# Gate products of four merge blocks between the last head pair's steps, and one decay product per head

## The chip, the cores and the metric

The kernel runs on one core of one Trainium2 chip. The metric is the device time of one execution in microseconds (us), taken as the median of several runs. A core has five engines with instruction queues of their own, which meet only through semaphores: TensorE (PE in the profile; its weight loads are PEld), VectorE (DVE), ScalarE (ACT), GpSimd (POOL) and the sync engine (SP), which here issues the large loads.

## The reference

Two decoder layers on 512 tokens of width 1024, all in fp32. A layer adds a gated mixer of three attention branches and then a feed-forward part of retrieved experts:

```python
h = h + hybrid_mixer(rms_norm(h, norm1_g[l]), ...)
h = h + peer_ffn(rms_norm(h, norm2_g[l]), ...)

def hybrid_mixer(xn, ...):
    proj = einsum('bsd,dc->bsc', xn, w_in)     # q, k, v of branches A, B, C; forget logits; gate logits
    oa, ob, oc = (dilated mixture, forgetting attention, sliding window)
    gates = sigmoid(gate_logits.reshape(b, s, 3, D_MODEL) + b_gate)
    merged = gates[:, :, 0] * (oa @ w_br_a) + gates[:, :, 1] * (ob @ w_br_b) + gates[:, :, 2] * (oc @ w_br_c)
    return merged @ w_out
```

In branch B the logits get a decay: the running sum of the log sigmoid of the forget logits at the query minus that at the key.

## The kernel before

Weights arrive as one stream of 1 MB chunks of 128 x 2048 numbers. The sync engine loads chunk after chunk into two raw buffers (`load_raw`, L345); ScalarE copies a chunk into a high part of reduced precision (`split_hi`, L469), VectorE takes the difference as a low part (`split_lo`, L770), and TensorE multiplies with three matmuls per pair of operands, high x high, low x high and high x low (`product`, L1202 to L1204). Chunks use the two buffers in turn: chunk c can be split when chunk c-2 has been used (`w_used`), and be loaded when chunk c-2 has been split (`lo_done`). `ahead` splits the next chunk while one is in use.

A layer's mixer runs so. The first projection is followed by three head pairs, `attention(hp, last)`, each with 12 steps: four 128-query tiles of each branch. In a step w, two heads at a time, TensorE makes the logits (L1307, for branch B also the decay, L1312 and L1313), VectorE adds the mask and takes the maxima (L897 to L905), ScalarE takes exponentials (L556), VectorE scales the rows by their sums (`scaled`, L917), TensorE transposes them (`turn`, L1325), ScalarE copies them out of PSUM (L569), and TensorE multiplies them with the values (`values`, L1344). After each branch ScalarE and VectorE split the outputs (L586, L821).

The order of the work is written out by hand. A middle pair (the first two of a layer) has `slot(i)` calls between its steps, in which TensorE makes the next pair's projection, 64 groups of three matmuls in PSUM banks 4 to 7; it uses banks 0 and 1 for logits, bank 2 for turned rows and bank 3 for outputs. The last pair has no such work. It uses banks 4 and 5 as a second set for logits, 6 for the second head's turned rows and 7 for every second output, and its calls stand in another order:

```python
for w in range(NW):
    if last and w + 2 < NW:
        logits(w + 2)
    if not last and w >= 1:
        values(w - 1)
    turn(w, 0)
    slot(PRE_SLOTS + 2 * w)
    turn(w, 1)
```

Then comes the merge: 24 blocks M (8 column blocks x 3 branches), each with one chunk that holds the gate weights (8 groups) and the branch weights (3 groups) of a block. TensorE makes the gate product in bank 4 or 5 and the branch product in bank 6 or 7; after both ScalarE takes the sigmoid (L600), VectorE multiplies and adds up (L956, L959), and a third branch's sum is split for the output projection (L604, L963), whose matmuls follow.

Of the kernel before, what the change touches and what calls it, by code (L numbers as in the profile page):

```python
# [20 lines left out]
ALU = mybir.AluOpType  # L21
# [35 lines left out]
M_BLOCKS = 4  # L57
# [3 lines left out]
F_ROWS = 32 * (HP - 1) + 2  # L61
# [6 lines left out]


def logits_bank(w, hh, last):  # L70
    return hh + (4 if last and w % 2 else 0)


def turn_bank(hh, last):
    return 6 if last and hh else 2


def o_bank(g, last):
    return 7 if last and g % 2 else 3


# [94 lines left out]

def blocks(br, qi):

    return list(range(max(0, qi - 1) if br == 2 else 0, qi + 1))


def build(nc, a, out):
# [4 lines left out]
    with ExitStack() as ctx:  # L187
# [3 lines left out]
        def sem(name):  # L191
# [16 lines left out]
        bforget = sb("bforget_sb", [F_ROWS, DEPTH])  # L208
# [20 lines left out]
        cum_h, cum_l = sb("cum_h", [F_ROWS, T], F32R, heads), sb("cum_l", [F_ROWS, T], F32R, heads)  # L229
# [71 lines left out]
        sig_done, gated, acc_link, mg_hi_done, mg_lo_done, out_ps = (  # L301
            sem(n) for n in ("sig_done", "gated", "acc_link", "mg_hi_done", "mg_lo_done", "out_ps"))
# [161 lines left out]
        def _(act):  # L464
# [38 lines left out]
            for l in range(DEPTH):  # L503
# [38 lines left out]
                act.activation(cum_h[:], fg[:, 1], ACT.Copy).then_inc(cum_hi, 1)  # L542

                def attention(hp, last):
# [4 lines left out]
                    for w in range(NW + 1):  # L549
# [11 lines left out]
                        if w >= NT + 1 and (w - NT - 1) % NT == 0:  # L561
                            o_hi_split(b, hp, (w - NT - 1) // NT, last)
                        for hh in range(2 if w > 0 else 0):
# [5 lines left out]
                            act.activation(pT[:, hh, 0:nk], ps[turn_bank(hh, last)][:, 0:nk], ACT.Copy).then_inc(pt_done, 1)  # L569
# [7 lines left out]
                    o_hi_split(b, hp, NG - 1, last)  # L577

                def tasks(hp, w, last):
                    if w in SPLIT_HI_AT and not last:  # L580
                        c = SPLIT_HI_AT[w]
                        ahead(lp + KV_CHUNKS // 2 + (hp + 1) * (PROJ_CHUNKS // 2) + c // 2, c % 2)

                def o_hi_split(b, hp, g, last):
                    act.wait_ge(pv_done, NW * b + NT * g + NT + 1)
                    act.activation(oT_hi[:, bass.ds(hp * 3 + STEPS[NT * g][0], 1), :].rearrange("p o t -> p (o t)"),  # L586
                                   ps[o_bank(g, last)][:], ACT.Copy).then_inc(o_hi, 1)
# [4 lines left out]

                for j in range(NK // M_BLOCKS):
                    for m in range(3 * M_BLOCKS):
                        p, s, M = lp + P_MRG + 3 * M_BLOCKS // 2 * j + m // 2, m % 2, l * C_MRG + 3 * M_BLOCKS * j + m
                        cb, br = M_BLOCKS * j + m // 3, m % 3
                        ahead(p, s)
                        act.wait_ge(w_used, 2 * p + s + 1 + CR)
                        act.wait_ge(gated, M + 1)
                        act.activation(gates[:, s], ps[4 + s][:], ACT.Sigmoid,  # L600
                                       bias=bgate[:, l, bass.ds(cb * 3 + br, 1)]).then_inc(sig_done, 1)
                        if br == 2:
                            act.wait_ge(acc_link, 2 * (l * NK + cb) + 2)
                            act.activation(mg_hi[:, cb], acc[:], ACT.Copy).then_inc(mg_hi_done, 1)  # L604
# [161 lines left out]
        def _(dve):  # L766
# [51 lines left out]
            def o_split_lo(b, hp, g, last):  # L818
                o = bass.ds(hp * 3 + STEPS[NT * g][0], 1)
                dve.wait_ge(o_hi, NG * b + g + 1)  # L820
                dve.tensor_tensor(oT_lo[:, o, :].rearrange("p o t -> p (o t)"), ps[o_bank(g, last)][:],  # L821
# [5 lines left out]
            for l in range(DEPTH):  # L827
# [50 lines left out]
                def attention(hp, last):  # L878
# [7 lines left out]
                    def maxima(w):  # L886
# [5 lines left out]
                        for hh in range(2):  # L892
# [4 lines left out]
                            dve.tensor_tensor_reduce(lg[:, w % 2, hh, 0:nk], ps[logits_bank(w, hh, last)][:, 0:nk], m, SCALE, -3e38,  # L897
# [22 lines left out]
                    for w in range(NW):  # L920
                        maxima(w)
                        if w in SPLIT_LO_AT and not last:
                            c = SPLIT_LO_AT[w]
                            ahead(lp + KV_CHUNKS // 2 + (hp + 1) * (PROJ_CHUNKS // 2) + c // 2, c % 2)
# [9 lines left out]
                        if w >= NT + 1 and (w - NT - 1) % NT == 0:  # L934
                            o_split_lo(b, hp, (w - NT - 1) // NT, last)
                    if last:
                        scaled(NW - 1)
                    o_split_lo(b, hp, NG - 1, last)
# [5 lines left out]
                dve.tensor_tensor(cum_l[:], fg[:, 1], cum_h[:].bitcast(F32), ALU.subtract).then_inc(cum_lo, 1)  # L944
# [3 lines left out]

                for j in range(NK // M_BLOCKS):
                    for m in range(3 * M_BLOCKS):  # L950
                        p, s, M = lp + P_MRG + 3 * M_BLOCKS // 2 * j + m // 2, m % 2, l * C_MRG + 3 * M_BLOCKS * j + m
                        cb, br = M_BLOCKS * j + m // 3, m % 3
                        ahead(p, s)
                        dve.wait_ge(sig_done, M + 1)
                        dst = acc if br == 0 else part
                        dve.tensor_tensor(dst[:], gates[:, s], ps[6 + s][:], ALU.mult).then_inc(gated, 1)  # L956
                        dve.wait_ge(gated, M + 1 + CR)
# [684 lines left out]
```

## Time and profile before

| what | us |
|---|---|
| median of 3 runs | 3478.31 |
| lowest and highest run | 3473.88, 3479.82 |
| the profiled execution, its own time | 3471.4 |
| its span, first to last instruction | 3469.6 |

Times in rows are us from the start of the span. "Busy" counts an engine's instructions while they run; matmuls are pipelined, so neighbours overlap and the distance of two starts says what one costs. What stands in brackets behind a row is how long the engine had been idle and who released it. The granted clock (PEclk) is a share of TensorE's full 2.4 GHz.

### The profile page before, as it was taken

Reading aid. Unit: us, or ns where it says so; the run is one execution under the profiler, and the core shown is the slowest. Engines: PE = TensorE matmul, PEld = TensorE weight load, DVE = VectorE, ACT = ScalarE, POOL = GpSimd, SP = SyncE. Lnnn points to the kernel's source line nnn. Section 1 sums busy time; section 2 is a strip of 40 time slices with the busy share of each in tenths; the row PEclk is TensorE's granted clock in tenths of the full one; section 3 lists DMA queues with packets and bytes.
Section 4 is the critical chain, followed back from the end, with each engine's and each line's share of the span. In section 5 each row is a group of like instructions: output and inputs, shape, how many; then the busy total and the mean of one; then the engine's idle time right before and its main releaser. Section 6 shows DMA issues by size and latency. Waiting matters only on the chain.

```text
span 3469.6 us, 52713 instructions
## 1 busy us (share of the span) xinstructions
PE 3392.4 (98%) x18344; PEld 2950.2 (85%) x18344; DVE 2635.9 (76%) x4954; ACT 1586.1 (46%) x2443; POOL 1098.8 (32%) x681
## 2 busy tenths in 40 slices
PE   7999999999999999999999899999999999999998
PEld 6767878999999988777777688789999998887877
DVE  5564448999997688888865544399999977888887
ACT  4553332457775333333345533334577753333333
POOL 0000003773333354444200000147633333544442
PEclk9999999999999999999999999999999999999999
DMA  3113422569999999999721033225799999999996
GB/s 149 61 37 109 146 103 86 181 232 373 365 373 387 367 381 372 375 371 378 287 98 62 25 134 133 104 76 199 262 371 368 366 390 367 381 371 372 378 375 247
DMA packets 226922, 885.90 MB, mean 255 GB/s; under 512 B 20752, under 2 KB 70304, under 8 KB 178000
## 3 DMA queue, kind: packets, MB, share of 16 engines
q1 hardware_dynamic: 121136, 478.99, 37.5%
q0 software_dynamic: 83648, 304.09, 23.3%
q10 hardware_dynamic: 21984, 100.94, 7.2%
q8 instruction: 76, 1.25, 0.1%
q14 instruction: 78, 0.64, 0.1%
HBM read 781.17 MB, written 102.76 MB: 255 GB/s over the span
## 4 chain that ended last, share of the span: by engine, by line
PE 82%; DVE 9%; issue 3%; DMA 3%; ACT 3%; ACTq 0%; DVEq 0%; SPq 0%
PE bank L1202 18%; PE bank L1203 18%; PE bank L1204 18%; PE bank L1522 18%; PE bank L1486 5%; DMA raw<-in_stream 3%; DVE h L1103 3%; DVE lo L770 2%; PE bank L1325 1%; PE bank L1344 1%; PE bank L1307 1%; DVE act_in L1154 1%; ACT w_hi L733 1%; ACT hi L469 1%; PE bank L1435 1%
## 5 line engine op out<-in xcount | busy, mean ns | idle before, releaser
L1202 PE MATMUL bank<-xT_hi,hi 128*128 128x352 f32 (+1 forms) x2688 | 924.0, 344 | 2.1 <-DVE xT_lo L815 1.7
L1203 PE MATMUL bank<-xT_lo,hi 128*128 128x352 f32 (+1 forms) x2688 | 910.6, 339 | 0.0
L1204 PE MATMUL bank<-xT_hi,lo 128*128 128x352 f32 (+1 forms) x2688 | 909.4, 338 | 0.0
L770 DVE TENSOR_TENSOR lo<-raw,hi 128x2048 fp32r<-128x2048 f32 x304 | 696.3, 2291 | 260.9 <-ACT hi L469 259.9
L469 ACT ACTIVATE hi<-raw 128x2048 fp32r<-128x2048 f32 x324 | 620.1, 1914 | 362.4 <-PE bank L1522 198.3
L1522 PE MATMUL bank<-hi,w_hi 128*128 128x512 f32 x1536 | 611.6, 398 | 5.5 <-DVE w_lo L1156 4.9
L1522 PE MATMUL bank<-hi,w_lo 128*128 128x512 f32 x1536 | 608.9, 396 | 0.0
L1522 PE MATMUL bank<-lo,w_hi 128*128 128x512 f32 x1536 | 608.8, 396 | 0.0
L458 POOL DMA_INDIRECT rows<-in_v_rows,ids x256 | 391.0, 1527 | 454.9 <-DVE h L1103 369.4
L1202 PEld LDWEIGHTS bank<-xT_hi,hi 128*128 128x128 f32 x2688 | 505.5, 188 | 30.0 <-DVE xT_lo L815 2.2
L1204 PEld LDWEIGHTS bank<-xT_hi,lo 128*128 128x128 f32 x2688 | 505.3, 188 | 26.1
L1203 PEld LDWEIGHTS bank<-xT_lo,hi 128*128 128x128 f32 x2688 | 505.8, 188 | 24.9
L458 POOL DMA_INDIRECT rows<-in_u_rows,ids x256 | 322.5, 1260 | 541.1 <-DVE act_row L1100 453.8
L1522 PEld LDWEIGHTS bank<-hi,w_hi 128*128 128x128 f32 x1536 | 289.2, 188 | 84.7 <-DVE w_lo L1156 15.4
L1522 PEld LDWEIGHTS bank<-hi,w_lo 128*128 128x128 f32 x1536 | 289.3, 188 | 70.5
L1522 PEld LDWEIGHTS bank<-lo,w_hi 128*128 128x128 f32 x1536 | 289.4, 188 | 69.3
L1103 DVE SCALAR_TENSOR_TENSOR h<-rows,w_row,h 128x1024 f32<-128x1024 f32 x256 | 328.3, 1283 | 16.6
L733 ACT ACTIVATE w_hi<-act_in 128x768 fp32r<-128x768 f32 x128 | 108.3, 846 | 475.9 <-DVE act_in L1154 475.9
L1100 DVE CUSTOM_DVE_ANT_0 rows<-rows,x_row 128x1024 f32<-128x1024 f32 x256 | 300.4, 1220 | 0.1
L1156 DVE TENSOR_TENSOR w_lo<-act_in,w_hi 128x768 fp32r<-128x768 f32 x128 | 122.7, 959 | 126.5 <-ACT w_hi L733 126.5
L446 POOL TENSOR_TENSOR lo<-raw,hi 128x1024 fp32r<-128x1024 f32 x64 | 203.3, 3193 | 42.8 <-ACT hi L665 42.7
L1137 DVE TENSOR_SCALAR onehot<-iota_sb,idx1T,gT 128x128 f32<-128x128 f32 x768 | 202.9, 358 | 0.0
(211 smaller groups left out, 4343.2 us busy)
## 6 DMA issues: line engine op xcount, KB each, us to landing
raw<-in_stream SPq DMA_DIRECT2D x356, 1024.0 KB, 6.5
act_d<-act_s ACTq DMA_DIRECT2D x128, 384.0 KB, 6.6
gate_d<-gate_s ACTq DMA_DIRECT2D x24, 2048.0 KB, 11.2
act_in<-act_d SPq DMA_DIRECT2D x128, 384.0 KB, 7.1
gate_in<-gate_d SPq DMA_DIRECT2D x28, 1536.0 KB, 13.9
gate_in<-gate_d SPq DMA_DIRECT2D x16, 384.0 KB, 12.3
rows<-in_u_rows,ids POOLq DMA_INDIRECT x256, 8.3
rows<-in_v_rows,ids POOLq DMA_INDIRECT x256, 8.9
```

The costliest lines, as they stand in the source:

```text
L446: pool.tensor_tensor(lo[s][:, half], raw[s][:, half], hi[s][:, half].bitcast(F32), ALU.subtract).then_inc(lo_done if i else lo0_done, 1)
L458: pool.indirect_dma_start(rows[:, N % NR], None, a["u_rows" if n < E + P else "v_rows"], bass.IndirectOffsetOnAxis(which, 0)).then_inc(row ...
L469: act.activation(hi[s][:], raw[s][:], ACT.Copy).then_inc(hi_done, 1)
L770: dve.tensor_tensor(lo[s][:], raw[s][:], hi[s][:].bitcast(F32), ALU.subtract).then_inc(lo_done, 1)
L1100: last = dve.tensor_tensor_reduce(row, row, x_row[:], 1.0, 0.0, ALU.mult, ALU.add, act_row[:, k])
L1103: last = dve.scalar_tensor_tensor(out=h[:, ROWED], in0=row, scalar=w_row[:, k], in1=h[:, ROWED], op0=ALU.mult, op1=ALU.add)
L1137: last = dve.tensor_scalar(o[:, r, 0], iota[:], idx1T[:, t], gT[:, t], ALU.is_equal, ALU.mult)
L1202: pe.matmul(dst, a_[0], b_[0], start=first, stop=False)
L1203: pe.matmul(dst, a_[0], b_[1], start=False, stop=False)
L1204: return pe.matmul(dst, a_[1], b_[0], start=False, stop=last)
L1486: last = pe.matmul(ps[4 + slot][:, tile(r)], o[:, 1], o[:, 0], start=True, stop=True)
L1522: last = pe.matmul(ps[2 * tt + nh][:], wp[:, s, i, tile(tt)], v[vp][:, 2 * i + nh], start=False, stop=False)
```

## The change

- Each last pair now has slots too. In 27 slots (26 between the steps and one behind the last) TensorE makes the gate products of merge blocks 0 to 3, 32 groups of three matmuls of 512 columns, in banks 4 to 7, where the sums stay until the merge. Three groups stand in each of the first two slots, 5 in the last, and 21 are spread over the other 24. The second sets of banks and the other order of the last pair are gone; it runs as the middle pairs do, but with `logits(w + 2)` between the first head's turn and the first slot.
- The stream is laid out anew at the start of the merge: two chunks with the gate weights of two blocks each, two chunks with the branch weights of two blocks each, then a chunk per block as before. The number of chunks stays 24. Chunk 1 is split at steps 0 and 1 of the last pair, chunk 2 at steps 7 and 8.
- In the merge, blocks 0 to 3 have branch products only. From block 4 on the gate product goes to one of four banks and signals ahead of the branch product (`gate_ps`), and the branch products use banks 0 and 1. The output projection's banks are numbered accordingly.
- The forget logits are made twice, in four rows a pair. The running sum is kept in one tile, high part in two rows and low part in the other two, so that the decay of a head is one matmul of four rows and not two of two. Each projection matmul has 454 columns instead of 452.

```diff
-PROJ_CHUNKS, PROJ_PARTS, PROJ_COLS = 4, 2, 452
-F_COL, QA_COL, VA_COL = 0, HEADS, HEADS + 5 * P
+PROJ_CHUNKS, PROJ_PARTS, PROJ_COLS = 4, 2, 454
+F_COL, QA_COL, VA_COL = 0, 2 * HEADS, 2 * HEADS + 5 * P
+EARLY, EARLY_CHUNKS = 4, 2
...
+TURN_BANK, O_BANK, GATE_BANK = 2, 3, 4
+OUT_BANK = (2, 3, 0, 1), (4, 5, 6, 7)
...
+EARLY_GROUPS, EARLY_FIRST, EARLY_LAST = EARLY * NK, 3, 5
+LAST_HI_AT, LAST_LO_AT = {0: 0, 7: 1}, {1: 0, 8: 1}
...
+def early_groups(i):
+    if i <= PRE_SLOTS:
+        return EARLY_FIRST * i
+    spread = EARLY_GROUPS - EARLY_FIRST * PRE_SLOTS - EARLY_LAST
+    return EARLY_GROUPS if i > SLOTS else EARLY_FIRST * PRE_SLOTS + spread * (i - PRE_SLOTS) // (SLOTS - PRE_SLOTS)
+
+def merge_chunk(M):
+    return EARLY_CHUNKS + M // 2 if M < EARLY else M
...
 # ScalarE, merge
+                for M in range(C_MRG):
+                    c, cb, br = merge_chunk(M), M // 3, M % 3
+                    if M >= EARLY or M % 2 == 0:
+                        ahead(lp + P_MRG + c // 2, c % 2)
+                    if M < EARLY:
+                        act.wait_ge(w_used, 2 * (lp + P_MRG) + M // 2 + 1 + CR)
+                    else:
+                        act.wait_ge(gate_ps, l * (C_MRG - EARLY) + M - EARLY + 1)
+                    act.wait_ge(gated, l * C_MRG + M + 1)
+                    act.activation(gates[:, M % 2], ps[GATE_BANK + M % 4][:], ACT.Sigmoid,
+                                   bias=bgate[:, l, M:M + 1]).then_inc(sig_done, 1)
...
 # VectorE
-                dve.tensor_tensor(cum_l[:], fg[:, 1], cum_h[:].bitcast(F32), ALU.subtract).then_inc(cum_lo, 1)
+                dve.scalar_tensor_tensor(out=cum[:], in0=cum[:].bitcast(F32), scalar=bforget[:, DEPTH:DEPTH + 1], in1=fg[:, 1],
+                                         op0=ALU.mult, op1=ALU.add).then_inc(cum_lo, 1)
...
+                    dve.wait_ge(sig_done, l * C_MRG + M + 1)
+                    if M < EARLY and M % 2 == 0:
+                        dve.wait_ge(br_ps, l * (EARLY // 2) + M // 2 + 1)
+                    else:
+                        dve.wait_ge(w_used, 2 * (lp + P_MRG) + c + 1 + CR)
...
 # TensorE
+                def gate_groups(first, end, b):
+                    for g in range(first, end):
+                        M, k, c = g // NK, g % NK, g // (2 * NK)
+                        if g % (2 * NK) == 0:
+                            take(lp + P_MRG, c)
+                        if k == 0:
+                            bank_free(b, M)
+                        last = product(ps[GATE_BANK + M][:], at(chunk(c, P, 2 * NK), M % 2 * NK + k), at(xT, k), k == 0, k == NK - 1)
+                        if g % (2 * NK) == 2 * NK - 1:
+                            last.then_inc(w_used, 1)
...
-                            pe.matmul(dst[hh], select[of, hh], cum_h[of, keys], start=False, stop=False)
-                            pe.matmul(dst[hh], select[of, hh], cum_l[of, keys], start=False, stop=True).then_inc(s_ps, 1)
+                            pe.matmul(dst[hh], select[of, hh], cum[of, keys], start=False, stop=True).then_inc(s_ps, 1)
...
                     for w in range(NW):
+                        if w >= 1:
+                            values(w - 1)
+                        turn(w, 0)
                         if last and w + 2 < NW:
                             logits(w + 2)
-                        if not last and w >= 1:
-                            values(w - 1)
-                        turn(w, 0)
                         slot(PRE_SLOTS + 2 * w)
                         turn(w, 1)
-                        if last and w >= 1:
-                            values(w - 1)
...
                     values(NW - 1)
+                    if last:
+                        slot(SLOTS)
...
+                    if M < EARLY:
+                        w, first = chunk(s, P, 2 * HP), M % 2 * HP
+                    else:
+                        w, first = chunk(s, P, NK + HP), NK
+                        pe.wait_ge(sig_done, l * C_MRG + M - 3)
                         for k in range(NK):
-                            product(ps[4 + s][:], at(w, k), at(xT, k), k == 0, k == NK - 1)
+                            last = product(ps[GATE_BANK + M % 4][:], at(w, k), at(xT, k), k == 0, k == NK - 1)
+                        last.then_inc(gate_ps, 1)
+                    pe.wait_ge(gated, l * C_MRG + M + 1)
...
+                        last = product(ps[M % 2][:], at(w, first + k), at((oT_hi, oT_lo), k * 3 + br), k == 0, k == HP - 1)
```

## Rows read from the trace of the kernel before

**Rows 1.** The page: parts one and four, each one line.
```profile
PE 3392.4 (98%) x18344; PEld 2950.2 (85%) x18344; DVE 2635.9 (76%) x4954; ACT 1586.1 (46%) x2443; POOL 1098.8 (32%) x681
...
PE 82%; DVE 9%; issue 3%; DMA 3%; ACT 3%; ACTq 0%; DVEq 0%; SPq 0%
```
**Rows 2.** Stretches: second middle pair, last pair (first, second layer), first layer's merge.
```profile
core 0: us, PE busy (x) PEld busy (x) DVE busy (x) ACT busy (x) POOL busy (x), PEclk, DMA share, GB/s
153.50:225.50 72.00, 71.31 (x444) 54.31 (x442) 42.29 (x126) 38.57 (x95) 1.04 (x1) 1.00 0.16 59
225.50:272.25 46.75, 35.19 (x252) 22.92 (x250) 26.09 (x110) 25.44 (x82) 1.04 (x1) 0.89 0.00 1
1948.20:1995.95 47.75, 36.43 (x252) 23.83 (x250) 26.07 (x110) 25.43 (x82) 1.04 (x1) 0.86 0.00 1
272.25:454.50 182.25, 182.25 (x794) 148.85 (x793) 86.76 (x70) 65.51 (x56) 0.00 (x0) 1.00 0.39 135
```
**Rows 3.** Groups of TensorE, last pair: busy, mean ns, idle before and releasers.
```profile
L1325 PE MATMUL bank<-ident_sb,lg 128*128 128x128 f32 x54 | 10.9, 336 | 10.0 <-DVE lg L917 8.9 <-ACT pT L569 1.1
```
**Rows 4.** Stretches of the last pair, columns as in rows 2.
```profile
244.20:246.80 2.60, 0.05 (x2) 0.00 (x0) 2.37 (x11) 1.11 (x6) 0.00 (x0) 1.00 0.00 0
248.20:253.20 5.00, 4.44 (x25) 2.95 (x24) 2.87 (x17) 3.06 (x13) 0.00 (x0) 0.66 0.00 0
263.20:270.20 7.00, 6.04 (x34) 4.58 (x34) 1.34 (x4) 1.98 (x7) 0.00 (x0) 0.52 0.00 0
```
**Rows 5.** Timeline of TensorE, last pair: start, length, instructions merged in a row.
```profile
239.06 1.09 PE L1325 MATMUL bank<-ident_sb,lg 128*128 128x128 f32 x8 [0.42 <-ACT pT L569]
...
266.54 1.97 PE L1325 MATMUL bank<-ident_sb,lg 128*128 128x128 f32 x8 [0.65 <-ACT pT L569]
```
**Rows 6.** Timeline of ScalarE and VectorE at the start of the merge.
```profile
272.87 1.91 ACT L469 ACTIVATE hi<-raw 128x2048 fp32r<-128x2048 f32 x1
...
274.79 1.28 ACT L600 ACT_TABLE_LOAD   x1
274.81 2.29 DVE L770 TENSOR_TENSOR lo<-raw,hi 128x2048 fp32r<-128x2048 f32 x1 [1.11 <-ACT hi L469]
...
280.14 0.69 ACT L600 ACTIVATE gates<-bank,bgate_sb 128x512 f32<-128x512 f32 x1 [4.06 <-PE bank L1204]
...
280.86 0.69 DVE L956 TENSOR_TENSOR acc<-gates,bank 128x512 f32<-128x512 f32 x1 [3.76 <-ACT gates L600]
```
**Rows 7.** The page, part six: one load, KB and us to landing.
```profile
raw<-in_stream SPq DMA_DIRECT2D x356, 1024.0 KB, 6.5
```
**Rows 8.** Timeline of ScalarE behind the output projection.
```profile
490.50 1.28 ACT L490 ACT_TABLE_LOAD   x1
491.79 0.20 ACT L490 ACTIVATE rms<-eps 128x1 f32<-128x1 f32 x1
```
**Rows 9.** Timeline of TensorE, last pair: logits of a four-block step.
```profile
257.30 1.13 PE L1307 MATMUL bank<-kT,qT 64*128 64x512 f32 x4
```
**Rows 10.** Timeline of TensorE, middle pair: two neighbours of a slot.
```profile
193.51 0.36 PE L1202 MATMUL bank<-hi,xT_hi 128*128 128x452 f32 x1
...
193.71 0.37 PE L1203 MATMUL bank<-lo,xT_hi 128*128 128x452 f32 x1
```
**Rows 11.** Timeline of ScalarE, last pair: both heads' turned rows copied.
```profile
265.99 0.87 ACT L569 ACTIVATE pT<-bank 128x384 f32<-128x384 f32 x2 [1.80 <-PE bank L1344]
```
**Rows 12.** Timeline of TensorE, last pair: neighbouring decay matmuls of two steps.
```profile
255.91 0.33 PE L1312 MATMUL bank<-cum_h,select_sb 2*128 2x384 f32 x1
...
256.08 0.33 PE L1313 MATMUL bank<-cum_l,select_sb 2*128 2x384 f32 x1
...
258.70 0.39 PE L1313 MATMUL bank<-cum_l,select_sb 2*128 2x512 f32 x1
...
258.93 0.39 PE L1312 MATMUL bank<-cum_h,select_sb 2*128 2x512 f32 x1
```

More of the change, by code:

```diff
@@ L591, in _ @@
                 attention(HP - 1, True)
[L593 to L604, printed above, removed]
+                for M in range(C_MRG):
[9 more added lines that the diff above has]
+                                   bias=bgate[:, l, M:M + 1]).then_inc(sig_done, 1)
+                    if br == 2:
+                        act.wait_ge(acc_link, 2 * (l * NK + cb) + 2)
+                        act.activation(mg_hi[:, cb], acc[:], ACT.Copy).then_inc(mg_hi_done, 1)
                 for n in range(C_OUT):
@@ L921, in attention @@
                         maxima(w)
-                        if w in SPLIT_LO_AT and not last:
-                            c = SPLIT_LO_AT[w]
+                        at = LAST_LO_AT if last else SPLIT_LO_AT
+                        if w in at:
+                            c = at[w]
                             ahead(lp + KV_CHUNKS // 2 + (hp + 1) * (PROJ_CHUNKS // 2) + c // 2, c % 2)
@@ L975, in _ @@
                         hv = h[:, tt, r * T:(r + 1) * T]
-                        last = dve.tensor_tensor(hv, hv, ps[4 * r + tt][:], ALU.add)
+                        last = dve.tensor_tensor(hv, hv, ps[OUT_BANK[r][tt]][:], ALU.add)
                         if r == OUT_PARTS - 1:
@@ L1303, in logits @@
                             pe.wait_ge(cum_lo, l + 1)
-                        dst = [ps[logits_bank(w, hh, last)][:, 0:len(bl) * P] for hh in range(2)]
+                        dst = [ps[hh][:, 0:len(bl) * P] for hh in range(2)]
                         for hh in range(2):
@@ L1343, in values @@
                                     v = v_ab[:, kb, br * P + hh * DH:br * P + hh * DH + DH]
-                                done = pe.matmul(ps[o_bank(w // NT, last)][of, tile(qi)], v, pT[:, hh, tile(n)],
+                                done = pe.matmul(ps[O_BANK][of, tile(qi)], v, pT[:, hh, tile(n)],
                                                  start=n == 0, stop=n == len(bl) - 1)
@@ L1371, in attention @@
                     values(NW - 1)
+                    if last:
+                        slot(SLOTS)
                 proj_groups(0, 0, 3 * PROJ_GROUPS // 4)
@@ L1377, in _ @@
                     for tt in range(NT):
-                        last = pe.matmul(ps[F_BANK][32 * hp:32 * hp + 2, tile(tt)],
-                                         proj[:, tt, F_COL + 2 * hp:F_COL + 2 * hp + 2], ident[:], start=True, stop=True)
+                        last = pe.matmul(ps[F_BANK][32 * hp:32 * hp + 4, tile(tt)],
+                                         proj[:, tt, F_COL + 4 * hp:F_COL + 4 * hp + 4], ident[:], start=True, stop=True)
                 last.then_inc(f_ps, 1)
@@ L1409, in _ @@
                                 pe.wait_ge(mg_lo_done, NK * l + k + 1)
-                            last = product(ps[n // 2 * 4 + tt][:], at((mg_hi, mg_lo), k, tile(tt)), at(w, i), k == 0, k == NK - 1)
+                            last = product(ps[OUT_BANK[n // 2][tt]][:], at((mg_hi, mg_lo), k, tile(tt)), at(w, i), k == 0, k == NK - 1)
                         if s == 1 and tt < NT - 1:
@@ L1601, in layout @@
         br = np.stack([w_br_a[l], w_br_b[l], w_br_c[l]]).reshape(3, HP, P, NK, P).transpose(3, 0, 2, 1, 4)
-        both = np.concatenate([gate, br], axis=3)
-        stream[n:n + C_MRG, :, :(NK + HP) * P] = both.reshape(C_MRG, P, -1)
+        gate, br = gate.reshape(C_MRG, P, NK * P), br.reshape(C_MRG, P, HP * P)
+        for M in range(0, EARLY, 2):
+            stream[n + M // 2] = np.concatenate([gate[M], gate[M + 1]], axis=1)
+            stream[n + merge_chunk(M), :, :2 * HP * P] = np.concatenate([br[M], br[M + 1]], axis=1)
+        for M in range(EARLY, C_MRG):
+            stream[n + M, :, :(NK + HP) * P] = np.concatenate([gate[M], br[M]], axis=1)
         n += C_MRG
@@ L1612, in layout @@
     norms = np.stack([norm1_g, norm2_g], axis=1).reshape(2 * depth, NK, P)
+    forget = np.zeros((HP, 32, depth + 1), np.float32)
+    forget[:, 0:4, :depth] = np.tile(b_forget.reshape(depth, HP, 2).transpose(1, 2, 0), (1, 2, 1))
+    forget[:, 2:4, depth] = -1.0
+    forget = forget.reshape(32 * HP, depth + 1)[:F_ROWS]
     out = {
```

125 lines of the change are left out of this document (55 added, 70 removed).

## The prediction

> **What bounds the kernel now.** I read the page's first and fourth parts first: TensorE is busy for 98% of the span and makes up 82% of the chain that ended last [rows 1]. A busy TensorE is not a bound by itself, so I then cut one layer into its stages with the table of busy time by stretch [rows 2]. Three stages matter. A middle head pair takes 72.0 us, the last head pair 46.75 us in the first layer and 47.75 us in the second, and the 24 merge blocks 182.25 us. In the merge TensorE has no idle time at all, at full clock: 24 blocks x 33 matmuls = 792, so 182.25 / 792 = 0.230 us a matmul and 7.59 us a block. In the middle pair it idles for 0.7 us. In the last pair it idles for 11.6 of 46.75 us, and the granted clock is 0.89 on the mean (0.86 in the second layer). The groups of that stretch say what it waits for: its transposes stood 10.0 us, 8.9 of them behind VectorE's scaling of the softmax rows [rows 3]. So the last pair is a loop TensorE, VectorE, ScalarE, and not matmul work. There is room in it; the question is how much of the moved work fits.
>
> The clock tells of a second loss there. After an idle stretch of 2.6 us the next 5 us were granted 0.66, and the 7 us from 263.2 were granted 0.52 [rows 4], that is, largely the 1.2 GHz level and not the 2.4 GHz one. The same eight transposes took 1.09 us before and 1.97 us then [rows 5].
>
> **The change, part by part, for one layer.**
>
> *Merge.* Four blocks lose their gate products: 4 x 24 x 0.230 = 22.1 us. Five of the 32 groups (of three matmuls) run behind the last step, so 5 x 0.69 = 3.45 us come back at once. The rest, 27 groups or 18.6 us, goes into the pair. At the start of the merge something new is late. Weight chunk 3 (branch weights of blocks 2 and 3) can be split only when chunk 1 is used up, which is the end of the tail, 3.45 us after the last step. ScalarE then needs 1.91 us for its high part, VectorE 2.29 us for the low part [rows 6]; ScalarE goes on with the table load of 1.28 us and the first sigmoid of 0.69 us, and VectorE multiplies (0.69 us) only after its split. With about 0.3 us from a matmul's end to the next engine: 3.75, 5.66 (high part), 7.97 (low part), 8.66 (first product gated), and block 2 needs its output bank free. TensorE has by then done the tail and two branch products of 9 x 0.230 = 2.07 us each: 7.6 us. So it stands some 1.2 us. Block 3's bank is free at about 9.4, before block 2 ends at 10.8. Chunk 4 (high part from 8.2, low part to 12.4) is ready before block 3 ends at 12.9. Chunk 5 is loaded when raw buffer 1 comes free at 8.0, lands 6.5 us later [rows 7], and is split by 19, before block 4 ends at 20.5. From block 4 on each block is the old 7.59 us. The bounds of this wait are 0 and 9.6 us (two further waits of one split, 1.91 + 2.29, each); I take 1.2, the walk above. The merge gains 22.1 - 3.45 - 1.2 = 17.4 us.
>
> The Trainium skill ("ScalarE: Activation LUTs", section "What ACT_TABLE_LOAD costs") adds a drain of about 1.38 us to each table load, which would speak against this change: by it the wait at block 2 would be some 2.3 us and the two layers 2.2 us longer in sum. The trace does not agree: behind another table load, at 490.50, the next activation starts 0.01 us after its 1.28 us are over [rows 8].
>
> *The last pair.* What happens to its 46.75 us, term by term:
> - The clock. If the gate groups fill the gaps, the share below full clock goes: 0.11 x 46.75 = 5.1 us, leaving 41.6. Bounds 0 and 5.1; I take 5.1, since the middle pair, with groups in the same places, is granted 1.00 [rows 2].
> - The order and the banks. Four banks now hold gate sums, so the pair has one set of logits banks and one bank for the turned rows, as the middle pairs do. The logits of step w+2 come after the first transposes of step w instead of before them, and VectorE's next maxima wait for both. Ten such logits: one head's transposes are 2.25 blocks on the mean (27 blocks over 12 steps) at 1.09 / 8 = 0.14, and one head's logits are 2.25 x 1.13 / 8 [rows 5, 9]: 0.31 + 0.32 = 0.63 us a step, 6.3 us in all. Bounds 0 and 6.3; I take 5.5, as a part stands beside waits that are there now.
> - The two splits that now stand in the pair (steps 0 and 1, 7 and 8). VectorE is in the loop and is held 2 x 2.29 = 4.6 us; ScalarE's 2 x 1.91 run ahead of these and are counted at nothing (they cost 3.8 if their cover goes). Bounds 0 and 8.4; I take 4.6. Queued behind each low part are the scaled rows of the step before, and TensorE's turn waits for those. The loads that go with them meet a DMA share of 0.00 [rows 2], and the sync engine's queue holds only these loads, in the same order.
> - The gate work itself, 18.6 us. How much of a slot is hidden is read from the middle pair, which has the same order: its 64 groups of three matmuls at 0.20 us [rows 10] are 39.2 us, the loop without them would be 41.6 + 5.5 = 47.1, together 86.3, and it takes 72.0. So 14.3 us over 25 slots, 0.57 us a slot, are hidden: about the copy of one half out of the single turned bank (0.87 / 2 [rows 11]) and the hand-over. Of the new slots 21 hold one group of 0.69 us: 21 x 0.12 = 2.5 us show. The first two hold 6 groups, 4.14 - 1.14 = 3.0 us, half of which I put behind VectorE's first split. I take 4.0; the bounds are 0 and 18.6.
>
> The pair becomes 41.6 + 5.5 + 4.6 + 4.0 = 55.7 us. The lower end is the middle pair with its groups exchanged and everything as well hidden: 72.0 - 39.2 + 18.6 - 1.3 (decay, below) = 50.1. It grows by 9.0 us in the first layer (from 46.75) and 7.9 in the second (from 47.75).
>
> *Net of the two:* 17.4 - 9.0 = 8.4 and 17.4 - 7.9 = 9.5, together 17.9 us.
>
> *One decay product per head.* Two matmuls of 2 rows become one of 4. Starts lie 0.23 us apart at 512 columns and 0.17 at 384 [rows 12]; I put 0.115 on the two smaller forms. A pair loses 2 x (0.115 + 0.115 + 0.17 + 0.23) = 1.26 us. In the four middle pairs, where TensorE idles for 1%, that is 5.0 us. In the last pairs, where VectorE leads, I put it at nothing (bound 1.3 each). A two-row matmul of 512 columns takes the 0.23 us of a 128-row one in the merge [rows 2, 12], so a four-row product is taken as a two-row one.
>
> *The rest.* Each projection matmul has two columns more (454 for 452): 1,152 matmuls x 2 / 2.4 GHz = 1.0 us more. The forget logits' transposes take 4 stationary columns instead of 2 and the subtraction becomes one multiply-add of the same shape: nothing. "Gates signal ahead of branch products": sigmoid then runs beside the branch product, but TensorE waits for nothing in the merge today, so nothing, and the block's critical engine stays TensorE. The output projection's new bank order waits for the last gated products only at its third row tile, 5 us after they are issued: nothing. What covers all of these is the gapless matmul stream.
>
> **Sum:** 17.9 + 5.0 - 1.0 = 21.9 us less. The profiled execution took 3471.4 us, 1.8 around its span; minus 21.9 it would be 3449.5. The three runs' median is 3478.3, 6.9 above the profiled one, and a new measurement is a median of runs: 3456.4, which I forecast. About 0.2%, 7 us, is what a measurement of this kernel can tell from no change.
>
> **The rivals.**
> - *All hidden* (0.14). The pair takes 50.1. For it: the slots are less than half as long as the middle pair's. Against it: VectorE's two splits are in the loop. Gain 17.4 - 3.4 + 17.4 - 2.3 + 4.0 = 33.1: 3445.2.
> - *The clock stays down* (0.10). TensorE still waits at VectorE's splits and at the long steps, and the pair goes on being granted 0.89. Against it: the middle pairs. The pair takes 60.8, gain 3.3 + 4.4 + 4.0 = 11.7: 3466.6. The Trainium skill ("TensorE: Matmul & The Clock Gate", section "HAM oscillation") names idle gaps between bursts of matmuls as what brings the slow level back; by that rule, the dense slots should keep the fast one, and the rows on the idle stretch and the clock after it agree with it [rows 4].
> - *The start of the merge is bound by the splits* (0.09). Blocks 0 to 3 need only 2.07 us of TensorE each, while every chunk needs 4.2 us of ScalarE and VectorE after its buffer is released. Two more waits of one whole split cost 8.4 us a layer: the change then does not do what it says, gain 5.1, 3473.2, within 0.2%. Against it: the walk above, with 0.5 us to spare at chunk 4.
> - *The gate work is not hidden* (0.09), the other side. TensorE works in order; if the turned rows and copies are ready whenever a slot begins, the whole 18.6 us show instead of 4.0. The pair takes 70.3, the layers lose 6.2 and 5.1 us, the decay gives 4.0 back: 3485.6. It decides from a pair of some 66.7 us. For it: the single turned bank ties the two halves of a step together. Against it: 8.9 us of waiting behind VectorE are there today, and the new order adds to them.
> - *The forecast* (0.58): a pair of 53 to 60 us.
>
> **Numbers.** Faster by over 0.2%: 0.58 + 0.14 + 0.10 = 0.82; within 0.2%: 0.09; slower: 0.09. The range goes from 3443 (all hidden, with room for the medians' scatter) to 3474 (the start of the merge) and leaves out the last rival and the extremes of the first.
>
> **What would show it.** In the profile after: the last pair between its first transposes and its last values product at 53 to 60 us with the granted clock at 0.97 or more; 792 - 96 = 696 matmuls left in the merge and no idle time from block 4 on; one wait of 1 to 2 us at block 2 behind VectorE; middle pairs of 70.7 to 71 us. Wrong would be a pair above 66 us, a clock below 0.9 in it, or waits at blocks 3 to 5.

## The result

| | us |
|---|---|
| median after, 5 runs | 3460.95 (3457.89 to 3467.01) |
| median before, the same 5 rounds | 3478.31 (3473.88 to 3479.82) |
| ratio after to before | 0.9945, 95% interval 0.9933 to 0.9957 |
| the profiled execution after, its own time | 3459.45 |
| its span | 3457.7 |

The kernel became 17.4 us faster by the medians (15 to 23 by the interval), where 21.9 were forecast. The two profiled spans differ by 11.9 us only: the profiled execution of before was its fastest. The stage behind the second merge, which nothing here touches, took 1291.3 us in it, 1291.2 after, and 1297.0 in another trace of the kernel before, so some 6 us of a run's time come and go there. What follows compares stages, which repeat to 0.1 us where the clock is the same.

The stretches of the changed kernel (columns as in rows 2): second middle pair, last pair and merge of the first layer, last pair and merge of the second. A pair runs from its first transposes to the end of its last values product.

```profile
152.77:223.87 71.10, 70.41 (x436) 53.27 (x434) 42.26 (x126) 38.62 (x95) 1.04 (x1) 1.00 0.17 60
223.87:283.29 59.42, 52.13 (x325) 32.69 (x323) 30.83 (x112) 30.10 (x84) 1.04 (x1) 0.97 0.10 36
283.29:448.16 164.87, 164.09 (x714) 133.59 (x712) 82.02 (x68) 63.81 (x55) 0.00 (x0) 1.00 0.39 137
1940.30:2001.69 61.39, 53.60 (x325) 34.00 (x324) 30.98 (x112) 30.21 (x84) 1.05 (x1) 0.94 0.10 35
2001.69:2166.55 164.86, 164.08 (x713) 133.59 (x712) 82.01 (x68) 63.80 (x55) 0.00 (x0) 1.00 0.39 138
```

Against [rows 2], cut at the same instructions (the first transposes, the last values product, the first output product; the last pair of before is 46.72 and 47.79 and its merge 182.33 and 182.32 by them):

| stage | forecast | measured |
|---|---|---|
| merge, each layer | -17.4 | -17.46, -17.46 |
| last pair, first and second layer | +9.0, +7.9 | +12.70, +13.60 |
| a middle pair | -1.26 + 0.16 | -0.98 |

The sum over both layers is -34.9 + 26.3 - 3.9 = -12.5 us; the rest of the program gives +0.6. So the merge came out to a tenth of a microsecond, the decay nearly so, and the last pair was under-priced by 3.7 and 5.7 us. The prediction had asked to see a pair of 53 to 60 us at a clock of 0.97 or more: the first layer's meets that, the second's (61.39 us at 0.94) does not. The same pair was traced once more in a run whose edit lies behind it (e9_late, below). There the first layer's took 59.45 us at 0.97, and the second's 59.93:

```profile
1945.79:2005.72 59.93, 52.13 (x326) 33.21 (x324) 30.98 (x112) 30.22 (x84) 1.05 (x1) 0.97 0.10 36
```

So about 1.5 us of the second layer's 5.7 belong to the one execution and not to the change.

TensorE's two longest waits in the last pair of the first layer, before the first turn and before the turn behind the second split, and the logits of a four-block step early and late in the pair (timeline):

```profile
233.84 0.33 PE L1340 MATMUL bank<-ident_sb,lg 128*128 128x128 f32 x1 [1.53 <-DVE lg L923]
...
237.56 1.74 PE L1325 MATMUL bank<-kT,qT 64*128 64x512 f32 x4
...
263.64 0.44 PE L1340 MATMUL bank<-ident_sb,lg 128*128 128x128 f32 x2 [2.33 <-DVE lg L923]
...
271.47 1.13 PE L1325 MATMUL bank<-kT,qT 64*128 64x512 f32 x4
```

The same four instructions take 1.74 us behind the first wait and 1.13 later: the clock had fallen for some 4 us. The second layer has the same two waits, at 1950.26 (1.53 us) and 1979.20 (2.32 us). Granted clock behind each of the four (columns as in rows 2):

```profile
235.30:239.20 3.90, 3.90 (x13) 1.34 (x12) 1.78 (x8) 1.86 (x6) 0.00 (x0) 0.56 0.57 237
263.64:283.29 19.65, 18.38 (x117) 11.14 (x117) 7.71 (x29) 8.32 (x23) 0.00 (x0) 1.00 0.15 55
1950.26:1979.20 28.94, 23.85 (x157) 14.68 (x157) 16.47 (x67) 15.59 (x48) 0.00 (x0) 1.00 0.10 38
1979.70:1986.70 7.00, 7.00 (x25) 4.31 (x27) 1.80 (x9) 2.60 (x8) 0.00 (x0) 0.52 0.35 140
```

In the first layer the clock fell behind the shorter wait alone, in the second behind the longer alone. So the length of one wait does not tell whether it falls. The groups of that stretch (columns as in rows 3) show the waits shrunk from 10.0 us [rows 3] to 7.3, not gone:

```profile
L1340 PE MATMUL bank<-ident_sb,lg 128*128 128x128 f32 x54 | 10.9, 294 | 7.3 <-DVE lg L923 6.5 <-ACT pT L572 0.6
```

In the merge the one wait is where it was forecast, at block 2 (timeline of TensorE; who released it in brackets). The two starts lie 1.17 us apart, 0.23 of which is a matmul's own, so TensorE loses 0.9 us where 1.2 were forecast:

```profile
290.82 0.40 PE L1215 MATMUL bank<-oT_hi,lo 128*128 128x512 f32 x1
291.99 0.50 PE L1213 MATMUL bank<-oT_hi,hi 128*128 128x512 f32 x1 [0.78 <-DVE acc L967]
```

ScalarE and VectorE ahead of it (high part, table load, two sigmoids; low part, first gated product):

```profile
287.10 1.91 ACT L472 ACTIVATE hi<-raw 128x2048 fp32r<-128x2048 f32 x1 [3.10 <-PE bank L1215]
289.03 1.28 ACT L606 ACT_TABLE_LOAD   x1
290.33 1.27 ACT L606 ACTIVATE gates<-bank,bgate_sb 128x512 f32<-128x512 f32 x2
...
289.05 2.29 DVE L776 TENSOR_TENSOR lo<-raw,hi 128x2048 fp32r<-128x2048 f32 x1 [4.32 <-ACT hi L472]
291.26 0.68 DVE L967 TENSOR_TENSOR acc<-gates,bank 128x512 f32<-128x512 f32 x1
```

### The profile page after: what moved, and what is told of

It is laid out like the page before. It is cut to its first block, busy times and chain, and to the rows that moved or that the text cites. A ratio compares the mean times of both kernels' runs of the same rounds, so it can differ in the third digit from the quotient of the medians.

```text
span 3457.7 us, 52707 instructions
## 1 busy us (share of the span) xinstructions
PE 3386.8 (98%) x18296; PEld 2934.6 (85%) x18296; DVE 2635.9 (76%) x4954; ACT 1591.1 (46%) x2443; POOL 1100.4 (32%) x681
## 4 chain that ended last, share of the span: by engine, by line
PE 80%; DVE 9%; issue 4%; DMA 3%; ACT 3%; DVEq 0%; ACTq 0%; SPq 0%
PE bank L1213 18%; PE bank L1215 17%; PE bank L1214 17%; PE bank L1545 17%; PE bank L1509 5%; DVE lo L776 3%; DMA raw<-in_stream 3%; DVE h L1114 3%; PE bank L1325 1%; PE bank L1340 1%; DVE act_in L1165 1%; ACT w_hi L739 1%; PE bank L1359 1%; ACT hi L472 1%; PE bank L1458 1%
## 5 line engine op out<-in xcount | busy, mean ns | idle before, releaser
L1215 PEld LDWEIGHTS bank<-xT_hi,lo 128*128 128x128 f32 x2688 | 505.5, 188 | 26.3
L449 POOL TENSOR_TENSOR lo<-raw,hi 128x1024 fp32r<-128x1024 f32 x64 | 198.8, 3118 | 47.6 <-ACT hi L671 47.4
```

What stands on the lines that cost most here:

```text
L449: pool.tensor_tensor(lo[s][:, half], raw[s][:, half], hi[s][:, half].bitcast(F32), ALU.subtract).then_inc(lo_done if i else lo0_done, 1)
L1215: return pe.matmul(dst, a_[1], b_[0], start=False, stop=last)
```

## The experiments

My theory after the result: the pair's terms were mis-sized, most likely the part of the gate work that shows. The rivals: the order and banks, the splits, and the clock. The runs are told in the order that the argument needs; all stage times are of the first layer, with the second's behind a comma where it differs.

**The order and banks alone** (e1_order), on the kernel before:

```diff
 def logits_bank(w, hh, last):
-    return hh + (4 if last and w % 2 else 0)
+    return hh
 def turn_bank(hh, last):
-    return 6 if last and hh else 2
+    return 2
...
                     for w in range(NW):
-                        if last and w + 2 < NW:
-                            logits(w + 2)
-                        if not last and w >= 1:
+                        if w >= 1:
                             values(w - 1)
                         turn(w, 0)
+                        if last and w + 2 < NW:
+                            logits(w + 2)
```

> The kernel before, with only the last pair's order and banks of the change: one set of logits banks, one bank for turned rows, one for outputs, logits of step w+2 behind the first head's turn; no gate groups, no splits in the pair, the merge as it was. Forecast's theory (order and banks cost 5.5 us, the clock stays as low as before): the last pair takes some 52 us instead of 46.7. Rival (the order was undersized, and this is why the pair came out at 59.4 and not 55.7): 55 to 57 us. Second rival (order and banks cost nothing, other work hides them): 47 us.

Its last pairs:

```profile
226.74:292.57 65.83, 53.73 (x252) 30.89 (x251) 26.77 (x110) 26.82 (x82) 1.04 (x1) 0.56 0.00 1
1970.39:2033.62 63.23, 50.21 (x253) 29.21 (x251) 26.58 (x110) 26.65 (x82) 1.04 (x1) 0.62 0.00 1
```

All three expectations missed. The pair is 15 to 19 us longer, and the column that matters is the granted clock, 0.56 and 0.62. The first layer in two stretches:

```profile
226.74:236.00 9.26, 6.23 (x44) 4.12 (x42) 5.67 (x21) 4.80 (x14) 1.04 (x1) 0.90 0.00 0
236.00:292.57 56.57, 47.51 (x212) 26.77 (x209) 21.09 (x91) 22.02 (x68) 0.00 (x0) 0.50 0.00 1
```

From 236 to the end of the pair the clock is at the 1.2 GHz level; in the second layer it comes back for about 10 us in the middle. The waits are not what grew: TensorE idles for 65.83 - 53.73 = 12.1 us, and for 11.6 in the kernel before [rows 2]. It is busy for 53.7 us in place of 35.2 with the same instructions, and in a loop where TensorE is one of three partners every step gets longer. Ahead of the fall TensorE stands for 3.0 of 9.3 us; that this is what brings the fall is not shown by this run alone.

**A third of the gate work** (e2_third), on the changed kernel; the low parts of four gate products are left out:

```diff
-                        last = product(ps[GATE_BANK + M][:], at(chunk(c, P, 2 * NK), M % 2 * NK + k), at(xT, k), k == 0, k == NK - 1)
+                        last = pe.matmul(ps[GATE_BANK + M][:], chunk(c, P, 2 * NK)[0][:, M % 2 * NK + k], xT_hi[:, k],
+                                         start=k == 0, stop=k == NK - 1)
```

> The changed kernel with one matmul instead of three in each of the 32 early groups (high x high alone: the low parts of four gate products are left out), so 12.4 us of TensorE work go out of the pair. Forecast's theory (4.0 us of the gate work show): the pair falls from 59.4 by 3 to 4 us, to about 55.5. Rival (the gate work is what was undersized, some 8 us of it show): it falls by 7 to 8 us, to about 52. Rival (nothing is hidden): by 12.4, to 47.

```profile
224.22:291.58 67.36, 56.06 (x271) 31.95 (x269) 31.12 (x112) 30.27 (x84) 1.04 (x1) 0.67 0.09 32
1948.03:2015.37 67.34, 56.01 (x272) 31.94 (x270) 31.17 (x112) 30.23 (x84) 1.04 (x1) 0.67 0.09 32
```

With 12.4 us less work the pair is 8 us longer (67.36 for 59.42; 67.34 for 61.39). No theory had that sign. The clock, 0.67, suggests that the gate groups hold it up.

**Unread matmuls in the places of the groups** (e6_filler), the direct test of that: the first experiment's kernel with 81 products that nobody reads.

```diff
+FILL = (3, 3, 0, 1, 1, 1, 1, 1, 1, 1, 0, 1, 1, 1, 1, 1, 1, 1, 0, 1, 1, 1, 1, 1, 1, 1)
...
                     def slot(i):
-                        if not last:
+                        if last:
+                            if i == 0:
+                                pe.wait_ge(heads_act, 3 * b + 2)
+                            for g in range(FILL[i]):
+                                for k in range(3):
+                                    pe.matmul(ps[4][:], xT_hi[:, k, 0:P], xT_hi[:, k], start=True, stop=True)
+                        else:
```

> The first experiment's kernel (order and banks of the change in the kernel before, pair 65.8 and 63.2 us at clock 0.56 and 0.62) with matmuls that nobody reads in the places of the 27 groups: 81 products of 512 columns, 18.6 us at full clock, into a free bank; no splits in the pair, the merge as it was. Clock theory: though 18.6 us of work are added, the pair gets shorter, to 53 to 56 us, at a clock of 0.95 or more. Rival (the order itself costs the time): the pair stays at 65 or grows to over 70.

```profile
225.84:281.70 55.86, 51.78 (x334) 33.44 (x332) 26.61 (x110) 26.57 (x82) 1.04 (x1) 1.00 0.00 1
1957.01:2012.86 55.85, 51.77 (x333) 33.43 (x331) 26.59 (x110) 26.56 (x82) 1.04 (x1) 1.00 0.00 1
```

The pair with 18.6 us of added, useless work is 10 us shorter than without it (55.86 for 65.83; 55.85 for 63.23), at full clock throughout. The same transposes last 440 ns on the mean without the filling and 287 ns with it. This settles the clock theory: the order, the banks and the instructions are the same, and the two kernels differ by the filling and one wait ahead of it.

**Two unread matmuls instead of three** (e10_two):

```diff
-                                for k in range(3):
+                                for k in range(2):
                                     pe.matmul(ps[4][:], xT_hi[:, k, 0:P], xT_hi[:, k], start=True, stop=True)
```

> The filler experiment (pair 55.9 us at full clock) with two instead of three unread matmuls per group, 12.4 us of work instead of 18.6. Read only if the clock is at 0.97 or more: theory (in evenly spread slots about two thirds of the work show, as with the fourth matmul): the pair falls by 4 us to 52. Forecast's theory (a fifth shows): by 1.3 us, to 54.6. If the clock falls below 0.95, the pair gets longer instead, which again says that the work holds the clock.

```profile
226.01:280.29 54.28, 47.69 (x306) 29.16 (x304) 26.61 (x110) 26.48 (x82) 1.05 (x1) 0.97 0.00 1
1956.33:2009.43 53.10, 46.30 (x307) 28.29 (x305) 26.61 (x110) 26.48 (x82) 1.05 (x1) 1.00 0.00 1
```

The second layer, at full clock in both, is read: 6.2 us of work less shorten the pair by 2.75, so 0.44 of evenly spread work shows. That lies between the two expectations. (The first layer, at 0.97, gets 1.6 us shorter.) Carried on in a line to no filler at all it gives 53.10 - 0.44 x 12.4 = 47.6 us for the bare order at full clock. That is an estimate, and a low one if less shows in an emptier pair; what the runs bound is 53.1 from above. No run reaches the bare order at full clock, since the clock falls first.

**A fourth matmul in 28 of the 32 groups** (e7_fourth), on the changed kernel:

```diff
+                        if k < NK - 1:
+                            pe.matmul(ps[GATE_BANK + M][:], zero_r[:, 0:P], xT_hi[:, k], start=False, stop=False)
                         if g % (2 * NK) == 2 * NK - 1:
```

> The changed kernel with a fourth matmul in 28 of the 32 groups, zeros times data added to the same sum; 24 of them, 5.5 us at full clock, stand in the pair. Clock theory: the clock rises to 0.98 or more, which pays for a part; the pair changes by -1 to +3 us. Rival (work in the slots shows in full): the pair grows by 5.5 us, to 65.

```profile
224.02:285.36 61.34, 55.88 (x350) 36.79 (x348) 30.90 (x112) 30.19 (x84) 1.04 (x1) 1.00 0.10 35
```

The clock rises from 0.97 to 1.00 and the pair grows by 1.9 us (in the second layer from 0.94 to 1.00, and the pair stays at 61.34 for 61.39). Taking the clock's 0.03 x 59.42 = 1.8 us off the changed pair, its length at full clock is an estimated 57.6 (57.7 in the second layer, by 0.06 x 61.39); so 3.7 of the added 5.5 us show, two thirds. Against the 0.44 above that suggests that more of the next microsecond shows the fuller the pair is; it rests on one point in each of two kernels.

**The low parts of the two splits on GpSimd** (e3_pool), on the changed kernel:

```diff
 # GpSimd, behind the three copies of a layer
+                for c in range(EARLY_CHUNKS):
+                    split_lo(lp + P_MRG + (c + 1) // 2, (c + 1) % 2)
...
 # VectorE, last pair: no splits
-                        at = LAST_LO_AT if last else SPLIT_LO_AT
-                        if w in at:
+                        if w in SPLIT_LO_AT and not last:
```

> The changed kernel with the low parts of chunks 1 and 2 made by GpSimd instead of VectorE; the high parts stay where they are. Forecast's theory (VectorE's two splits cost their full 2 x 2.29 = 4.6 us in the pair): the pair falls from 59.4 to about 55. Rival (they stand in VectorE's waits or are hidden by gate groups): the pair stays within 1 us of 59.4. The merge stays at about 164.9.

Both expectations missed: the pair takes 66.26 us (66.23), 6.8 and 4.8 us more, at clock 0.92. The timeline of GpSimd and VectorE says why:

```profile
232.12 4.52 POOL L431 TENSOR_TENSOR lo<-raw,hi 128x2048 fp32r<-128x2048 f32 x1 [5.70 <-ACT hi L475]
232.29 4.39 DVE L914 TENSOR_SCALAR nmx<-mx 128x2 f32<-128x2 f32 x1
```

A VectorE instruction on 128 x 2 numbers, 0.17 us elsewhere, lasts as long as GpSimd's; the second split does the same at 263.8 (4.36 us). So the run does not answer its question; the splits came back to VectorE with interest. The Trainium skill ("SBUF — State Buffer", section "Who interferes with whom") describes it: GpSimd shares one pair of SBUF ports with VectorE, and whoever takes the pair second stands until the other's instruction is done. The two rows agree with it: VectorE's starts 0.17 us behind GpSimd's, and both end at 236.6 to 236.7.

**The groups where TensorE waits** (e5_waits), on the changed kernel:

```diff
-EARLY_GROUPS, EARLY_FIRST, EARLY_LAST = EARLY * NK, 3, 5
+EARLY_AT = (3, 5, 0, 1, 1, 1, 1, 1, 1, 1, 0, 2, 1, 1, 1, 4, 0, 1, 0, 1, 1, 1, 1, 1, 1, 1, 0)
...
 def early_groups(i):
-    if i <= PRE_SLOTS:
-        return EARLY_FIRST * i
...
+    return sum(EARLY_AT[:i])
```

> The changed kernel with the 32 groups placed by its own waits: two more in slot 1 (TensorE stood 1.5 us before the first turn), one more in slot 11 (0.85 us), three more in slot 15 (2.3 us behind the second split), one less in slot 16, none behind the last step. Theory (the pair was longer than forecast because the clock fell in these gaps): the clock of the pair rises from 0.97 and 0.94 to 0.99 or more, the pair stays at 58 to 59.5 us with five groups more in it, the merge falls from 164.9 to some 162; 3 to 5 us a layer less than the changed kernel. Rival (clock unimportant, gate work shows wherever it stands): the pair grows by 3.45 us to 63, the merge falls by as much, no net gain.

```profile
224.81:282.62 57.81, 54.03 (x340) 35.03 (x339) 30.82 (x112) 30.10 (x84) 1.04 (x1) 1.00 0.11 37
282.62:444.29 161.67, 160.64 (x699) 130.78 (x698) 81.99 (x68) 63.71 (x55) 0.00 (x0) 1.00 0.39 140
1935.92:1993.84 57.92, 54.13 (x341) 35.09 (x339) 30.88 (x112) 30.10 (x84) 1.04 (x1) 1.00 0.11 37
```

The clock theory holds: full clock, all 32 groups in a pair that is 1.6 and 3.5 us shorter than with 27 (just under the expected 58 to 59.5), and a merge shorter by 3.2. The kernel takes 3451.17 us as the median of 5 runs, a ratio of 0.9914 (0.99 to 0.9929) to the kernel before in the same rounds, so it is faster than both; its interval lies below that of the change (0.9933 to 0.9957). Against the changed pair at full clock, 57.6, the five added groups (3.45 us) show 0.2 us: work put into a wait that is there costs next to nothing.

**No second split in that pair** (e11_nosplit), on the kernel of the last experiment:

```diff
-LAST_HI_AT, LAST_LO_AT = {0: 0, 7: 1}, {1: 0, 8: 1}
+LAST_HI_AT, LAST_LO_AT = {0: 0}, {1: 0}
...
+                ahead(lp + P_MRG, 1)              # on ScalarE and VectorE, ahead of the merge
                 for M in range(C_MRG):
```

> The kernel with the groups placed by the waits (pair 57.8 us at full clock, merge 161.7) with chunk 2 split behind the pair instead of at steps 7 and 8. Forecast's theory (a split holds VectorE and the loop for its 2.29 us): the pair falls to 55.5. Rival (with the groups under it the split costs nothing, the pair is TensorE's own work): 57.3 to 57.8. The merge grows by 3 to 5 us, since blocks 0 and 1 wait for chunk 2.

```profile
225.05:282.48 57.43, 53.93 (x340) 35.05 (x338) 28.64 (x111) 28.38 (x83) 1.04 (x1) 1.00 0.05 19
282.48:450.91 168.43, 163.17 (x698) 132.58 (x697) 84.32 (x69) 65.59 (x56) 0.00 (x0) 0.98 0.39 141
```

The pair falls by 0.4 us: with groups under it, a split on VectorE costs next to nothing. The merge pays 6.8 us for it, more than the 3 to 5 expected, since the wait lowers the clock as well; the timeline has it (starts 0.43 us apart for 0.23):

```profile
287.55 0.79 PE L1212 MATMUL bank<-oT_hi,hi 128*128 128x512 f32 x1 [5.00 <-DVE lo L774]
...
288.14 0.63 PE L1213 MATMUL bank<-oT_lo,hi 128*128 128x512 f32 x1
288.57 0.63 PE L1214 MATMUL bank<-oT_hi,lo 128*128 128x512 f32 x1
```

**One decay product alone** (e4_decay), on the kernel before: the forget columns twice, one tile `cum`, and

```diff
-                            pe.matmul(dst[hh], select[of, hh], cum_h[of, keys], start=False, stop=False)
-                            pe.matmul(dst[hh], select[of, hh], cum_l[of, keys], start=False, stop=True).then_inc(s_ps, 1)
+                            pe.matmul(dst[hh], select[of, hh], cum[of, keys], start=False, stop=True).then_inc(s_ps, 1)
```

> The kernel before with one decay product per head alone (and its two columns more per projection matmul). Theory: each middle pair loses 1.26 us and gains 0.16, so 72.0 becomes 70.9, and the last pair, where VectorE leads, stays within 0.5 us of 46.7. Rival (a product of four rows costs as much as two of two): the middle pairs stay at 72.0 or get 0.16 longer.

```profile
154.47:225.58 71.11, 70.42 (x437) 53.28 (x435) 42.27 (x126) 38.60 (x95) 1.04 (x1) 1.00 0.16 60
225.58:274.97 49.39, 38.84 (x244) 24.13 (x243) 26.17 (x110) 25.38 (x82) 1.04 (x1) 0.76 0.00 1
1953.98:2004.02 50.04, 39.01 (x245) 24.65 (x243) 26.15 (x110) 25.43 (x82) 1.05 (x1) 0.76 0.00 1
```

The middle pair is 71.11 us, as in the changed kernel: all its gain there is this part. In the unfilled last pair, which was to stay within 0.5 us, eight matmuls less came with 2.7 us more, 49.39 for 46.72, at a clock of 0.76 for 0.89.

**The kernel before once more** (e8_before), no edit.

> The kernel before once more, for its stages on this chip. If the clock in the last pair is a matter of chance from run to run, the pair is longer or shorter than 46.7 by the share below full clock; if it is fixed by the kernel, the pair is 46.7 within 0.5 us and the clock 0.89.

```profile
225.13:271.82 46.69, 35.02 (x252) 22.86 (x251) 26.08 (x110) 25.43 (x82) 1.04 (x1) 0.89 0.00 1
1948.70:1995.45 46.75, 35.17 (x252) 22.93 (x251) 26.07 (x110) 25.43 (x82) 1.04 (x1) 0.89 0.00 1
```

Three of the four last pairs of before that were traced stand at 0.89 and 46.7 us, the fourth at 0.86 and 47.8 [rows 2]. So in these two executions the clock there is set mostly by the kernel's own pattern, and the 0.76 of the decay run is outside what these four show; that it is the eight matmuls and not chance rests on one execution with two pairs.

**The sigmoid behind the branch product** (e9_late), on the changed kernel:

```diff
-                        last.then_inc(gate_ps, 1)
...
-                        act.wait_ge(gate_ps, l * (C_MRG - EARLY) + M - EARLY + 1)
+                        act.wait_ge(w_used, 2 * (lp + P_MRG) + c + 1 + CR)
```

> The changed kernel with the sigmoid of blocks 4 to 23 released by the end of the branch product, as before the change, instead of by the end of the gate product. Theory (the early signal gains nothing, as TensorE has no wait in the merge): the merge stays at 164.9 us within 0.3. Rival (with four gate banks and the smaller blocks the early signal is what keeps TensorE fed): the merge grows by 2 us or more.

```profile
283.12:447.97 164.85, 164.08 (x713) 133.59 (x712) 81.98 (x68) 61.66 (x54) 0.00 (x0) 1.00 0.38 136
```

The merge is 164.85 us for 164.87. The early signal gains nothing.

## Why the prediction was right, and where it was off

The direction, the mechanism and the range were right: the merge gives up what leaves it, the pair takes in most of it for less than its own length, and the balance is a gain. The likeliest time was 4.5 us too low by the medians. That it came so near is in part luck, since the terms of the pair were off both ways. Step by step:

- **The merge: right.** 22.1 us less, 3.45 back, a wait of 0.9 for 1.2 at block 2 behind VectorE's product, no others; -17.46 for -17.4. The walk gave 3.75, 5.66, 7.97 and 8.66 us behind the pair for the start and end of the high part, the end of the low part and that of the first product; the rows show 3.81, 5.72, 8.05 and 8.65. The rival in which the splits bind its start did not come. The drain that the Trainium skill ("ScalarE: Activation LUTs", section "What ACT_TABLE_LOAD costs") adds to a table load is not there in this stretch either: the load starts at 289.03, takes 1.28 us, and the sigmoids start at 290.33.
- **The clock: its bounds were wrong.** "The share below full clock goes ... Bounds 0 and 5.1; I take 5.1." Of it an estimated 0.03 x 59.42 = 1.8 us stayed in the first layer and 0.06 x 61.39 = 3.7 in the second. The worst that I allowed for was the old pair's 0.89. But the same order without filling is granted 0.56 and makes the pair 15 to 19 us longer than before (e1_order), and with a third of the filling 0.67 (e2_third). The rival of a clock that stays down was the right one to name, and what it can cost was priced far too low. Its first sign was also read too closely: the 5 us at 0.66 do not follow the idle stretch at once [rows 4]; the 1.4 us between were still granted 1.00.
- **The order, the banks and the gate work: too low together.** At full clock the forecast has 47.1 + 4.0 = 51.1 us for them; the filler pair, which has the order and as much work but no splits, takes 55.86 (e6_filler), 4.8 more. How these 4.8 divide stays open. By the line of e10_two the bare order takes 47.6, as forecast, and the work shows 8.2 of its 18.6 us; if less shows in an emptier pair, the order takes more and the work less. What the runs bound is 53.1 us for the bare order from above, and so 2.75 us for the work from below. The cover of 0.57 us a slot had no firm source: the middle pair has another order (its logits come behind the second turn), and it holds four splits, 4 x 2.29 = 9.2 us by the price that the prediction itself puts on a split, which were left out of its sum. With them the same sum gives 0.94.
- **The splits: too high.** 4.6 us were forecast. The changed pair at full clock is an estimated 57.6 and the filler pair, without splits but with the second decay products, 55.86: some 1.8 us, or up to 3 if the second decay products cost their whole 1.26 there. With groups under it the second split costs 0.4 (e11_nosplit).
- **Put together:** at full clock the pair is an estimated 57.6 us (57.7 in the second layer) where 55.7 was forecast, 1.9 more: +4.8 for order and gate work, about -2.8 for the splits. The clock adds its 1.8 (3.7), which gives the 3.7 (5.7) by which the pair was under-priced. The parts are differences of runs and of that estimate, so that they add up proves nothing.
- **The decay: nearly right in size.** A middle pair lost 0.98 us where 1.26 - 0.16 = 1.10 was forecast. "At nothing" in the last pair was not measured in the filled pair; in the unfilled one the product came with 2.7 us more (e4_decay).
- **The early sigmoid at nothing: right** (e9_late).
- Of the rivals, "all hidden" and "not hidden" each hold for a part: groups in real waits are free (e5_waits), the last of evenly spread ones show by an estimated two thirds (e7_fourth).

## What to carry to other kernels

Matmuls moved into a latency-bound stage, one whose length is set by engines waiting for each other, can pay twice: they leave the stage that TensorE binds, and they hold its clock where it waits. So price such a stage at full clock and state the clock apart, with a floor at the 1.2 GHz level and not at the level that the old trace happens to show; and take banks or order away from such a loop only together with the filling. Place the work by the waits of the new trace rather than evenly: five groups put into two large waits and one small one cost an estimated 0.2 us of their 3.45, and the kernel gained another 0.3% in the median.

## What the runs showed of the hardware that was not expected

- Less matmul work made a stage longer three times: 12.4 us less gave +8 us (e2_third), the filler's 18.6 us taken out gave +10 (e6_filler against e1_order), eight decay matmuls less +2.7 (e4_decay). In each the granted clock fell with it, to 0.67, 0.56 and 0.76 of 2.4 GHz; the third rests on one execution.
- A busy share does not tell it: the slowed pair of the first experiment has TensorE busy for 53.7 of 65.8 us (82%), the last pair of before (e8_before) for 35.0 of 46.7 (75%) at a higher clock. The same instructions last longer.
- A GpSimd instruction of 4.52 us held a VectorE instruction on 128 x 2 numbers for 4.39 us (e3_pool).
- Which wait the clock falls behind is not fixed: in the changed kernel's first layer it fell behind a wait of 1.53 us and not behind one of 2.33, in its second layer behind one of 2.32 and not behind one of 1.53.
